# The three-tap depthwise convolution of the feed-forward block on VectorE and ScalarE in place of TensorE

## The edit

The convolution matmuls and the diagonals are gone. ScalarE reads each PSUM group twice: once as before for `ur`, and once with Identity, which scales by the centre tap and adds the bias, into an f32 tile `cen`. Two scalar-tensor operations on VectorE then add the left and the right tap in place. The GELU reads `cen`, and the last VectorE operation multiplies two tiles in SBUF. The up groups alternate between PSUM banks 0 to 3 and 4 to 7 by chunk.

```diff
@@ -1065,7 +1065,7 @@
             return gtail[:, c - 20, :]
         NUR = 2
         ur = ABF(o, [128, NUR, 2, NSEG * FPP]); o += NUR * 2 * NSEG * FPP * 2
-        fdg = ABF(o, [128, NUR, 6, 128]); o += NUR * 6 * 256
+        cen = AF32(o, [128, NUR, 4, 512]); o += NUR * 4 * 2048
         gl = ABF(o, [128, 2, 512]); o += 2048
         assert o <= SBYTES, o
         oldk = [("lruT", c_) for c_ in range(4)] + [("confT", c_) for c_ in range(4)] + \
@@ -1084,16 +1084,9 @@
                 ffn_up.cur = (slot_view(s_, 8, 512), wk_)
             wv_, wk_ = ffn_up.cur
             slot = c % NUR
-            for k in range(3):
-                for hv in range(2):
-                    col = k * 44 + hv * 22 + c
-                    dve_ts(fdg[:, slot, k * 2 + hv, :], identb[:], V(l, "fcw", col, 1), ALU.mult, ["identb", "vecs"],
-                           [akey(("fdg", slot))] if ((k == 0 and hv == 0) or (k == 2 and hv == 1)) else [], eng="pool")
-            banks = {}
             for hv in range(2):
                 for th in range(2):
-                    bk = (hv * 2 + th)
-                    banks[(hv, th)] = bk
+                    bk = (c % 2) * 4 + (hv * 2 + th)
                     co = hv * 256 + pi * 128
                     mm_group(bk, [(wv_[:, kc, co:co + 128], hT[:, kc, th * 512:(th + 1) * 512]) for kc in range(8)],
                              r=wk_ + hkeys(th))
@@ -1101,6 +1094,9 @@
                     dst = ur[:, slot, hv, :].rearrange("p (s t) -> p s t", s=NSEG)[:, 2 * th:2 * th + 2, 1:1 + SEG]
                     P.add("act", lambda e, dst=dst, src=src: e.activation(out=dst, in_=src, func=AF.Copy),
                           r=[pskey(bk), "ur_init"], w=[akey(("ur", slot, hv, th))])
+                    act(cen[:, slot, hv * 2 + th, :], PB(bk), AF.Identity, [pskey(bk), "vecs", "ur_init"],
+                        [akey(("cen", slot, hv, th))], bias=V(l, "fcb", hv * 22 + c, 1),
+                        scale=V(l, "fcw", 44 + hv * 22 + c, 1))
             for hv in range(2):
                 uvv = ur[:, slot, hv, :].rearrange("p (s t) -> p s t", s=NSEG)
                 rk_ = [("ur", slot, hv, 0), ("ur", slot, hv, 1), "flag"]
@@ -1113,18 +1109,18 @@
             j, pi, c = item
             slot = c % NUR
             for th in range(2):
-                cbk = {}
                 for hv in range(2):
-                    bk = 4 + hv * 2 + th
-                    cbk[hv] = bk
                     uvv = ur[:, slot, hv, :].rearrange("p (s t) -> p s t", s=NSEG)
-                    mm_group(bk, [(fdg[:, slot, k * 2 + hv, :], uvv[:, 2 * th:2 * th + 2, k:k + SEG]) for k in range(3)],
-                             r=[("ur", slot, hv, 0), ("ur", slot, hv, 1), ("urh", slot, hv, 0), ("urh", slot, hv, 1),
-                                ("fdg", slot)])
-                act(gl[:, th, :], PB(cbk[0]), AF.Gelu_apprx_tanh, [pskey(cbk[0]), "vecs"], [akey(("gl", th))],
-                    bias=V(l, "fcb", c, 1))
-                dve_stt(gTc(c)[:, th * 512:(th + 1) * 512], PB(cbk[1]), V(l, "fcb", 22 + c, 1), gl[:, th, :],
-                        ALU.add, ALU.mult, [pskey(cbk[1]), ("gl", th), "vecs", "ur_init"], [akey(("gT", c, th))])
+                    acc = cen[:, slot, hv * 2 + th, :].rearrange("p (s t) -> p s t", s=2)
+                    ck_ = ("cen", slot, hv, th)
+                    rk_ = [("ur", slot, hv, 0), ("ur", slot, hv, 1), ("urh", slot, hv, 0), ("urh", slot, hv, 1),
+                           ck_, "vecs"]
+                    for k in (0, 2):
+                        dve_stt(acc, uvv[:, 2 * th:2 * th + 2, k:k + SEG], V(l, "fcw", k * 44 + hv * 22 + c, 1), acc,
+                                ALU.mult, ALU.add, rk_, [ck_])
+                act(gl[:, th, :], cen[:, slot, th, :], AF.Gelu_apprx_tanh, [("cen", slot, 0, th)], [akey(("gl", th))])
+                dve_tt(gTc(c)[:, th * 512:(th + 1) * 512], cen[:, slot, 2 + th, :], gl[:, th, :], ALU.mult,
+                       [("cen", slot, 1, th), ("gl", th), "ur_init"], [akey(("gT", c, th))])
 
         for i in range(len(ffn_items) + 1):
             if i < len(ffn_items):
```

## The program it belongs to

```python
def _dwconv(x, w, b, pad_left):          # depthwise, here K = 3, centred
    ...
    return y + b.astype(x.dtype)

def _conv_ffn(h, lp):
    u = h @ lp['ffn_w_up']                                    # 1024 -> 2 * 2816
    u = _dwconv(u, lp['ffn_conv_w'], lp['ffn_conv_b'], FFN_CONV // 2)
    g, v = jnp.split(u, 2, axis=-1)
    return (jax.nn.gelu(g, approximate=True) * v) @ lp['ffn_w_down']
```

## The kernel as it stood

| | before |
|---|---|
| time, median of 3 runs | 1789.75 us (1789.6 to 1989.42) |
| profiled execution, its own time | 1791.37 us |
| its span, slowest core | 1789.8 us |
| spans of the 8 cores | 1779.7 to 1789.8 us |
| TensorE busy | 1443.0 us (81%) |
| VectorE busy | 818.5 us (46%) |
| ScalarE busy | 733.1 us (41%) |
| GpSimd busy | 401.1 us (22%) |

### Its profile

The page is one execution under the profiler, slowest core; times in us unless marked ns, Lnnn a source line. Parts: engine busy times, 40 slices in busy tenths (PEclk is TensorE's granted clock), DMA queues, the critical chain, the costliest instruction groups (busy, mean ns, idle before and its releaser), DMA issues.

```text
span 1789.8 us, 22945 instructions; the slowest of 8 cores (1779.7 to 1789.8 us)
## 1 busy us (share of the span) xinstructions
PE 1443.0 (81%) x7314; PEld 667.5 (37%) x7314; DVE 818.5 (46%) x1136; ACT 733.1 (41%) x1072; POOL 401.1 (22%) x761
## 2 busy tenths in 40 slices
PE   3488888669991999999738879784999379999982
PEld 3244433224440444444314544231444134444432
DVE  1559855644445122221386893655444612222125
ACT  1228666552216344330241865665221453334014
POOL 1200265013211233311201015600331033232100
PEclk8699998879996999999969999886999789999995
DMA  9988421118890443539907842010888033533702
GB/s 194 138 122 109 60 27 18 10 13 76 74 116 7 53 60 48 57 40 111 123 12 91 134 72 27 9 19 0 80 77 109 12 48 51 67 41 38 72 5 94
DMA packets 225652, 112.50 MB, mean 63 GB/s; under 512 B 131264, under 2 KB 222848, under 8 KB 225536
## 3 DMA queue, kind: packets, MB, share of 16 engines
q0 software_dynamic: 214960, 98.91, 47.2%
q1 hardware_dynamic: 10576, 12.13, 2.2%
HBM read 203.59 MB, written 6.32 MB: 117 GB/s over the span
## 4 chain that ended last, share of the span: by engine, by line
PE 59%; DVE 21%; ACT 10%; issue 6%; DMA 3%; DVEq 0%; SPq 0%; ACTq 0%; POOLq 0%
PE ps L397 56%; ACT sb_arena L372 6%; DVE sb_arena L746 6%; DVE sb_xT L375 3%; DVE sb_arena L874 3%; DVE sb_arena L375 2%; DMA sb_wsl<-w_in_ext 2%; DVE sb_arena L379 2%; ACT sb_hT L372 1%; ACT L372 1%; DMA sb_arena<-x 1%; DVE sb_arena L381 1%; PE ps L920 1%; PE ps L921 1%; ACT sb_xT L372 1%
## 5 line engine op out<-in xcount | busy, mean ns | idle before, releaser
L397 PE MATMUL ps<-sb_hT,sb_wsl 128*128 128x512 bf16 x2976 | 675.2, 386 | 138.5 <-ACT sb_hT L372 76.5
L397 PEld LDWEIGHTS ps<-sb_hT,sb_wsl 128*128 128x128 bf16 x2976 | 295.1, 99 | 505.5 <-issue 167.9
L379 POOL TENSOR_SCALAR sb_arena<-sb_identb,sb_vecs 128x128 bf16<-128x128 bf16 x512 | 194.4, 402 | 255.3 <-PE ps L397 191.6
L397 PE MATMUL ps<-sb_arena 128*128 128x512 bf16 (+3 forms) x816 | 213.6, 364 | 10.1 <-DVE sb_arena L622 9.4
L372 ACT ACTIVATE sb_arena<-ps,sb_vecs 128x512 f32<-128x512 f32 (+1 forms) x200 | 136.8, 687 | 204.0 <-PE ps L397 168.1
L1102 ACT ACTIVATE sb_arena<-ps 128x512 bf16<-128x512 f32 x176 | 105.6, 600 | 225.2 <-PE ps L397 225.2
L379 DVE TENSOR_SCALAR sb_arena<-sb_arena,sb_flag 128x3 bf16<-128x3 bf16 x176 | 40.8, 314 | 306.6 <-ACT sb_arena L1102 306.1
L372 ACT ACTIVATE sb_arena<-ps 128x256 bf16<-128x256 f32 (+4 forms) x224 | 97.7, 459 | 145.2 <-DVE sb_arena L375 96.8
L375 DVE TENSOR_TENSOR sb_arena<-sb_arena 128x512 bf16<-128x512 f32 (+3 forms) x128 | 105.4, 828 | 79.1 <-ACT sb_arena L372 68.4
L375 DVE TENSOR_TENSOR sb_arena<-ps,sb_arena 128x512 f32<-128x512 f32 x96 | 66.2, 691 | 129.6 <-PE ps L397 78.8
L372 ACT ACTIVATE sb_arena<-sb_xT 128x1024 bf16<-128x1024 f32 x32 | 32.7, 1052 | 221.9 <-PE ps L921 165.0
(11 more groups left out here) (107 smaller groups left out, 1485.0 us busy)
## 6 DMA issues: line engine op xcount, KB each, us to landing
sb_wsl<-w_mod POOLq DMA_DIRECT2D x24, 1024.0 KB, 11.0
sb_wsl<-ffn_w_up POOLq DMA_DIRECT2D x44, 512.0 KB, 8.1
sb_wsl<-w_in_ext POOLq DMA_DIRECT2D x12, 1024.0 KB, 11.7
sb_wsl<-w_merge POOLq DMA_DIRECT2D x48, 256.0 KB, 6.8
sb_wsl<-ffn_w_down POOLq DMA_DIRECT2D x16, 704.0 KB, 8.6
sb_wsl<-w_branch POOLq DMA_DIRECT2D x48, 128.0 KB, 8.8
sb_arena<-x SPq DMA_DIRECT2D x8, 512.0 KB, 17.1
sb_wsl<-w_out POOLq DMA_DIRECT2D x4, 1024.0 KB, 12.7
```

The source lines that it names most:

```text
L379: return P.add(eng, lambda e: e.tensor_scalar(out=out, in0=in0, scalar1=s1, scalar2=0.0, op0=op0, op1=ALU.add), r=r, w=w)
L397: ins = e.matmul(outap, lt, rh, start=(i == 0), stop=(i == n - 1))
```

## Timing with the edit

Slower: a run takes 5.1% more time than it did.

| | before | after |
|---|---|---|
| time, median | 1789.99 us (10 runs) | 1880.04 us (10 runs) |
| ratio | | 1.0506, 95% interval 1.0494 to 1.0518 |
| span of the profiled execution, slowest core | 1789.8 us | 1877.6 us |
| TensorE busy | 1443.0 us (81%) | 1374.2 us (73%) |
| VectorE busy | 818.5 us (46%) | 1054.3 us (56%) |

What follows compares the result with a forecast made beforehand. The prediction took a ring of waits between VectorE and ScalarE as the bound: a lap of 11.8 us against 9.5, 2.3 us more for 44 chunks, about 101 us, giving 1889 us, 8 times in 10 between 1845 and 1935.

Steps and rivals of the forecast that it cites:

- slower at 0.86: Whole kernel: chance 0.86 of slower by over 2%, against 0.09 within 2% and 0.05 faster by over 2%.
- TensorE sets the pace before, at 9.5 us a chunk: Up-projection before: TensorE never idle, 6.91 us of up matmuls plus about 2.6 us of convolution a chunk, 44 times.
- Neither of the two engines' sums is the pace; their orders make a ring: Up-projection after: ScalarE 6.9 us, VectorE 8.9 us a chunk; program order makes them wait for each other in a ring.
- The terms of the lap, 11.8 us in all: One chunk's ring: evictions, hand-over, halos, scalar-tensor operations, product, GELU and gaps sum to 11.8 us against 9.5.
- Evictions 4.5 us: ScalarE's part of the lap: four copies and three Identities, 4.5 us.
- pad tokens with their hand-over 0.46: VectorE's two halo operations after the fourth copy: hand-over 0.1 us and halos 0.36 us.
- six scalar-tensor operations and a product 5.2: VectorE's convolution work on the lap: six scalar-tensor operations and one product, 5.2 us.
- GELU 0.7: ScalarE's second GELU of a chunk, which closes the ring: 0.7 us.
- gaps between dependent operations 0.9: Gaps between dependent operations in a lap: about 0.9 us, estimated from the 0.1 us of a hand-over.
- 44 times 2.3 us is 101 us: Both up-projection stretches: 2.3 us more for each of 44 chunks, about 101 us added.
- TensorE's lower clock costs little: TensorE, 6.9 us busy in 11.8, may get a lower clock; with nearly 5 us to spare, little is added.
- The strongest other way, VectorE's own sum as the pace, about 1765 us: Rival: engines slip past one another, VectorE's 8.9 us sets the pace, 0.6 us a chunk back, about 1765 us.

## Afterwards

### Why the prediction was right

The prediction was 1889 us with a range of 1845 to 1935 and slower at 0.86; 1880 us was measured. The main cause of the slowdown is the order of the work on two engines: VectorE waits in a chunk for ScalarE's fourth copy of the chunk after it before it may go on with the convolution, and ScalarE's evictions stand behind a GELU that waits for that convolution (an eviction is ScalarE reading a matmul result out of PSUM, here twice for each group). This lap, a ring of waits that repeats once in each of the 44 chunks, is 11.17 us where TensorE had set 9.5 us. With nothing changed but the place of VectorE's pad-token operations the kernel took 1795.8 us, 84 us less.

- *TensorE sets the pace before, at 9.5 us a chunk.* Right: it had no idle time in the stretch, and 12 fewer matmuls are 2.6 us a chunk that could have been won. With twelve matmuls put back into the changed kernel the lap stayed at 11.17 us and the kernel took 1896.8 us, so the 2.6 us were worth nothing in the lap and only some 5 us a layer where the stretch fills.
- *Neither of the two engines' sums is the pace; their orders make a ring.* Right, and it is the step that decided the sign. The sums were given as 6.9 us for ScalarE and 8.9 us for VectorE, both below 9.5; read alone they say faster. With the same 1.5 us of VectorE work a chunk left out, the kernel took 1877.1 us where that work was off the ring and 1843.4 us where it was on it.
- *The terms of the lap, 11.8 us in all.* Evictions 4.5 us (4.57 measured, with the gaps among them), pad tokens with their hand-over 0.46 (0.37), six scalar-tensor operations and a product 5.2 with their gaps counted apart (5.60 together), GELU 0.7 (0.63), gaps between dependent operations 0.9. The operations by themselves sum to 10.86 us by the trace, against 10.8 in the prediction, and the gaps are there as estimated: two scalar-tensor operations on one tile take 1.60 us and not 1.50, the Identity begins 0.09 us after the copy that reads the same bank, a product 0.17 us after the operation it needs, and an operation 0.11 us after one of the other engine, about 0.95 us in a lap. The mis-sized term is the overlap, which the sum put at nothing: an operation that needs nothing of the one ahead of it on its engine begins 0.08 to 0.10 us before that one ends. That happens seven times in a lap and takes back about 0.65 us, so the lap was 11.17 us. An Identity eviction was put at 0.69 us and measured 0.78, which copies and GELU, a little shorter than assumed, in part made up for.
- *44 times 2.3 us is 101 us.* It was 44 times 1.67 us, 73 us. What the sum had left out came near to filling the difference: the stretch now ends with a convolution that TensorE waits for. In layer 0 TensorE was through with its last chunk and stood idle for 30.8 us before the down projection, whose first matmuls then ran at the low clock. Filling and draining the stretch cost 5 us a layer more than before (the time from the first up matmul to the first down matmul grew by 42 us in each layer, and 22 laps are 37 of them), and about 4 us lie outside them. Two errors of opposite sign thus left the total within 9 us; that it came so close is luck.
- *TensorE's lower clock costs little.* Right for the lap: the granted clock in the stretch fell from 0.99 to 0.85, and the run with twelve matmuls a chunk put back had 1.00 (0.89 in the changed kernel, both from 600 to 790 us) and the same lap. What the low clock cost at the start of the down projection was not measured by itself.
- *The strongest other way, VectorE's own sum as the pace, about 1765 us.* The bound is real, only not for this order, and it was put 1.1 us a chunk too high: with the pad tokens at the head of their own convolution and the products behind all eight scalar-tensor operations the lap was 7.79 us and the kernel took 0.978 of the time before the change on the same chip.

The Trainium skill, *PSUM — Partial Sum Buffer*, section "Engine vs sequencer instructions", says that the queues of ScalarE, VectorE and GpSimd are strictly first in, first out. The trace agrees: in the lap shown, and in those around it, VectorE is idle for 2.36 us ahead of 0.36 us of pad-token work, with a convolution ready behind it.

The Trainium skill, *Perfetto Trace Analysis*, section "Identifying the Most-Contended Engine", advises optimizing the engine with the highest occupancy first, and adds that matmul occupancy misjudges how close TensorE is to its limit, which is to be judged by its share of peak arithmetic and the busy share of its weight loads. In this stretch TensorE is first by the busy share of either: matmuls are busy 216.57 of 217 us and weight loads 97.39, against 84.29 on ScalarE and 51.73 on VectorE. Yet moving its convolution to VectorE and ScalarE made the kernel 5.1% slower. The trace agrees on the engine, but the rule names where time could be won and not what sets the pace once the work has been moved.

### What to carry to other kernels

Before moving work to engines that look idle, write down the program order of each of them over two iterations and follow the waits round: if the engines wait for each other once in a lap, the pace is the length of that lap, not the largest sum of work. A small operation that prepares the next iteration (here 0.36 us of pad tokens) should not be issued ahead of the large work of this one if it has to wait for another engine. When a part of a lap is shortened, ask what comes last then: with two scalar-tensor operations on the lap left out, a GELU came out from under the work that was removed, and 37 us were gained instead of 66.

### What the runs showed of the hardware

- The gap between two operations on one engine went by whether the second needed the first. Two scalar-tensor operations of 748 ns, the second adding to the result of the first, took 1.60 us, a gap of 0.10 us; where it needed nothing of the first, it began 0.08 to 0.10 us before the first had ended (on ScalarE a copy at 697.95 us, with the Identity ahead of it running to 698.05). Mixed, the two cancel: eight scalar-tensor operations in four such pairs took 6.15 us, where their own times sum to 5.98, and a copy of 0.59 us with an Identity of 0.78 came every 1.36 us. From one engine to another the gap was 0.10 to 0.11 us.
- A scalar-tensor operation on 128x512 with a bf16 and an f32 operand in SBUF took 748 ns, as long as one that reads an f32 operand from PSUM (751 ns), and an Identity from PSUM to f32 with a scale and a bias from SBUF took 777 ns, where a GELU with only a bias from SBUF took 687 ns.
- TensorE's clock follows what the engine does: after 30.8 us without work the first matmuls of the down projection came every 0.43 us (the 1.2 GHz level) for about 4 us, then every 0.216 us (2.4 GHz). Within the stretch a burst after a wait of 3.89 us was partly slow and took 9.63 us instead of 7.07, and one after 2.63 us ran at full speed; but another was partly slow after only 2.20 us (8.75 us, behind a burst that had been slow itself), so the wait just ahead does not settle it. With 9.66 us of work and 1.52 us of wait in a lap the granted clock was 1.00. The Trainium skill, *TensorE: Matmul & The Clock Gate*, section "HAM oscillation — how this bites in real kernels", describes such a return to half rate in iterations that have a wait between two bursts. The trace agrees that it happens here, but the lap was 11.17 us at either clock, so it cost the stretch next to nothing.
